# A trunk's TensorE order turned: small state-space products and transposes set between weight products, GELU by blocks

**Trace summary.** One profiled execution on the slowest core, in us unless ns is written; L12 is line 12 of the kernel. 1 busy time (PEld: TensorE's weight loads), 2 busy tenths in 40 slices (PEclk: granted clock), 3 DMA queues, 4 the chain that ended last, 5 costly groups with the idle time before them and its releaser, 6 DMA issues.

```text
span 1758.3 us, 23573 instructions
## 1 busy us (share of the span) xinstructions
PE 1669.2 (95%) x8126; PEld 1397.2 (79%) x8126; DVE 1310.8 (75%) x1031; ACT 1021.5 (58%) x827; POOL 456.0 (26%) x378
## 2 busy tenths in 40 slices
PE   6999999999992999999999999999999999999992
PEld 5799878888891788888888888888888888888881
DVE  5532632044636889998999899989999999999997
ACT  4212222042222777777777777777777777777771
POOL 4818996000013022112211221112211211131111
PEclk9979998599996999999999999999999999999995
DMA  5212122023263799999999999999999999999955
GB/s 197 74 47 95 53 81 87 0 87 144 96 245 135 289 366 376 372 365 364 382 372 361 372 375 365 370 375 367 368 370 370 372 373 366 370 372 372 364 207 244
DMA packets 75364, 481.84 MB, mean 274 GB/s; under 512 B 12832, under 2 KB 12960, under 8 KB 20096
## 3 DMA queue, kind: packets, MB, share of 16 engines
q1 hardware_dynamic: 62784, 454.40, 68.2%
q0 software_dynamic: 9808, 17.98, 2.8%
q10 hardware_dynamic: 2736, 8.97, 1.4%
HBM read 476.44 MB, written 20.97 MB: 283 GB/s over the span
## 4 chain that ended last, share of the span: by engine, by line
PE 86%; POOL 7%; DVE 4%; DMA 1%; issue 1%; ACT 1%; POOLq 0%; ACTq 0%; DVEq 0%
PE bank L1490 20%; PE bank L1491 20%; PE bank L1494 20%; PE bank L1275 10%; PE bank L1292 4%; PE bank L1482 2%; PE bank L1472 2%; PE bank L1478 2%; PE bank L1336 1%; DVE big L1232 1%; PE bank L1399 1%; PE bank L1397 1%; POOL big L575 1%; POOL ring L580 1%; POOL ring L579 1%
## 5 line engine op out<-in xcount | busy, mean ns | idle before, releaser
L1067 DVE TENSOR_TENSOR w_lo<-ring,w_hi 128x2048 fp32r<-128x2048 f32 x384 | 873.3, 2289 | 63.7 <-ACT w_hi L784 59.3
L784 ACT ACTIVATE w_hi<-ring 128x2048 fp32r<-128x2048 f32 x384 | 737.3, 1920 | 261.5 <-PE bank L1494 261.5
L1490 PE MATMUL bank<-w_hi,x_hi 128*128 128x512 f32 x1032 | 402.9, 390 | 0.2 <-DVE x_lo L1166 0.2
L1491 PE MATMUL bank<-w_hi,x_lo 128*128 128x512 f32 x1032 | 402.8, 390 | 0.0
L1494 PE MATMUL bank<-w_lo,x_hi 128*128 128x512 f32 x1032 | 276.2, 389 | 0.0
L1491 PEld LDWEIGHTS bank<-w_hi,x_lo 128*128 128x128 f32 x1032 | 193.9, 188 | 41.5
L1494 PEld LDWEIGHTS bank<-w_lo,x_hi 128*128 128x128 f32 x1032 | 193.8, 188 | 41.0
L1490 PEld LDWEIGHTS bank<-w_hi,x_hi 128*128 128x128 f32 x1032 | 194.1, 188 | 39.4 <-DVE x_lo L1166 0.7
L625 POOL DMA_INDIRECT y_rows<-big,put x32 | 32.9, 1027 | 689.4 <-ACT big L833 689.4
L1490 PE MATMUL bank<-w_hi,a_hi 128*128 128x512 f32 x512 | 202.1, 395 | 0.0
L1491 PE MATMUL bank<-w_hi,a_lo 128*128 128x512 f32 x512 | 199.4, 389 | 0.0
(11 more groups left out here) (288 smaller groups left out, 2188.0 us busy)
## 6 DMA issues: line engine op xcount, KB each, us to landing
ring<-we SPq DMA_DIRECT2D x389, 1024.0 KB, 6.9
ring<-wt SPq DMA_DIRECT2D x33, 1024.0 KB, 4.8
big<-y_rows SPq DMA_DIRECT2D x8, 1024.0 KB, 11.9
big<-x ACTq DMA_DIRECT2D x8, 512.0 KB, 6.7
h_rows<-big ACTq DMA_DIRECT2D x4, 512.0 KB, 5.5
out<-big SPq DMA_DIRECT2D x4, 512.0 KB, 3.2
big<-dmask SPq DMA_DIRECT2D x1, 1024.0 KB, 9.0
big<-h_rows,get POOLq DMA_INDIRECT x33, 9.7
```

Source lines behind the costliest of these rows:

```text
L784: act.activation(w_hi[hi_slot(s)], ring[:, ring_slot(s), :], ACT.Copy).then_inc(w_rounded, 1)
L1067: TT(w_lo[slot], ring[:, slot, :], w_hi[hi_slot(s)].bitcast(F32), ALU.subtract).then_inc(w_split, 1)
L1490: MM(dst, hi[:, k0 + k, :], w_h[:, k, :], start=(first and k == 0), stop=False)
L1491: MM(dst, lo[:, k0 + k, :], w_h[:, k, :], start=False, stop=False)
```

**Old kernel.**

- median of 3 runs: 1764.6 us (1760.22 to 1766.82)
- profiled execution: 1760.16 us, span 1758.3 us
- TensorE busy: 1669.2 us (95%)
- mean granted TensorE clock: 0.954
- trunk up to the routing, from the span's start: about 530 us
- TensorE idle ahead of ua, ahead of ub: 0.7 us, 1.9 us
- u, q, k and gates: one 128x512 product starts after another: 0.227 us at full clock, 0.43 us at half

**Computes.**

```python
h = rms_norm(x, norm_mix_g[layer])
proj = h @ w_in[layer]
u_s5, q, k, v, g_ret, gate_a, gate_b = jnp.split(proj, SPLIT_POINTS, axis=-1)
y_s5 = s5_mixer(u_s5, ...)          # state scan per group, + d_skip * u, z = gelu(y)
                                    # returns z * sigmoid(z @ w_glu + b_glu)
y_a = y_s5 @ w_branch_s5[layer]
q, k = rotary(q, positions), rotary(k, positions) * (RET_DK ** -0.5)
ret = head_group_norm(retention(q, k, v), ret_gn_g[layer])
y_b = (jax.nn.silu(g_ret) * ret) @ w_branch_ret[layer]
merged = jax.nn.sigmoid(gate_a) * y_a + jax.nn.sigmoid(gate_b) * y_b
x = x + merged @ w_out[layer]
x = x + moe_ffn(rms_norm(x, norm_ffn_g[layer]), ...)
```

**Patch.** The list of jobs and TensorE's program are reordered, and ScalarE's and VectorE's programs follow. q0 and q1 stand between u and ua, q2 between ua and ub. The kb products are issued inside k2 and k3, four float32 products (eight records) behind each of the 8 contraction blocks. xs follows v0 and v1. gb comes forward: gb0 behind ga; three small ys products (six records) behind each contraction block of gb1 to gb4; yc's transposes behind every second block of gb5 and gb6; yd's inside gb7. GELU and its rounding and splitting go by four blocks of 512 columns, and z waits for them block by block.

```diff
 _jobs("u", 4, "A")
+JOBS.extend([("q0", "V"), ("q1", "V")])
 _jobs("ua", BT, "A")
+JOBS.append(("q2", "V"))
 _jobs("ub", 4, "V")
-_jobs("q", HEADS, "V")
-_jobs("k", HEADS, "V")
+JOBS.extend([("q3", "V"), ("k0", "V"), ("k1", "V")])
 _jobs("hT", 8, "A")
-_jobs("kb", 2, "V")
-_jobs("xs", 4, "V")
+JOBS.extend([("k2", "V"), ("kb0", "V"), ("k3", "V"), ("kb1", "V")])
...
 _jobs("ga", KD, "A")
-_jobs("ys", 4, "V")
-_jobs("yc", BT, "A")
+JOBS.append(("gb0", "A"))
+for _i in range(4):
+    JOBS.extend([(f"gb{_i + 1}", "A"), (f"ys{_i}", "V")])
+JOBS.extend((f"yc{_i}", "A") for _i in range(4))
+JOBS.append(("gb5", "A"))
+JOBS.extend((f"yc{_i}", "A") for _i in range(4, BT))
+JOBS.append(("gb6", "A"))
 _jobs("yd", 4, "V")
-_jobs("gb", KD, "A")
+JOBS.append(("gb7", "A"))
...
-            step(act.activation(zT[:, :, :], zT[:, :, :], ACT.Gelu_apprx_tanh))
-            act.activation(z_hi[:, :, :], zT[:, :, :], ACT.Copy).then_inc(z_rounded, 1)
+            for c in range(4):
+                act.wait_ge(*emptied(f"yd{c}"))
+                step(act.activation(zT[:, c, :], zT[:, c, :], ACT.Gelu_apprx_tanh))
+                act.activation(z_hi[:, c, :], zT[:, c, :], ACT.Copy).then_inc(z_rounded, 1)
...
-            def channel_major(name, c0, rhs, k_tiles, first, jobs=None):
+            def channel_major(name, c0, rhs, k_tiles, first, jobs=None, aside=None):
...
-                    last.then_inc(bank_full, 1)
+                        if k == k_tiles - 1:
+                            last.then_inc(bank_full, 1)
+                        if aside:
+                            aside(m, k)
...
+            def taps(m, k):
...
+                for gp in (2 * k, 2 * k + 1):
+                    for n, (w, c) in enumerate(((pbr, s5in[:, 2, :]), (pbi, s5in[:, 1, :]))):
                         last = MM(b[:, gp * GRP:(gp + 1) * GRP],
...
+            for odd in range(2):
+                start(f"kb{odd}")
+                channel_major("k", C_K, hT, KD, None, range(2 + odd, 3 + odd), taps)
...
+            channel_major("gb", C_GB, hT, KD, None, range(1))
             pe.wait_ge(m0_ready, 1)
             pe.wait_ge(g_ready, 1)
             pe.wait_ge(scan_done, 1)
+            def outputs(m, k):
...
+                MM(b[:, col:col + NB], m0T[:, gg, :], ub[:, gg, :],
+                   start=True, stop=False)
+                MM(b[:, col + 1:col + NB], gre[p0:p0 + NS, gp, :, :].rearrange("p m c -> p (m c)"),
+                   xr[p0:p0 + NS, gp, 0:NB - 1], start=False, stop=False)
+                last = MM(b[:, col + 1:col + NB], gim[p0:p0 + NS, gp, :, :].rearrange("p m c -> p (m c)"),
+                          xi[p0:p0 + NS, gp, 0:NB - 1], start=False, stop=True)
...
             for i in range(4):
...
+                start(f"ys{i}")
+                channel_major("gb", C_GB, hT, KD, None, range(i + 1, i + 2), outputs)
...
+            channel_major("gb", C_GB, hT, KD, None, range(5, 7), by_block)
...
+            channel_major("gb", C_GB, hT, KD, None, range(7, 8), by_channel)
+            channel_major("z", C_GLU, (z_hi, z_lo), 4, lambda k: (z_split, k + 1))
```

More of the change, by code:

```diff
@@ L101 @@
 _jobs("u", 4, "A")
+JOBS.extend([("q0", "V"), ("q1", "V")])
 _jobs("ua", BT, "A")
+JOBS.append(("q2", "V"))
 _jobs("ub", 4, "V")
-_jobs("q", HEADS, "V")
-_jobs("k", HEADS, "V")
+JOBS.extend([("q3", "V"), ("k0", "V"), ("k1", "V")])
 _jobs("hT", 8, "A")
-_jobs("kb", 2, "V")
-_jobs("xs", 4, "V")
+JOBS.extend([("k2", "V"), ("kb0", "V"), ("k3", "V"), ("kb1", "V")])
 for _h in range(HEADS):
     JOBS.extend([(f"v{2 * _h}", "A"), (f"v{2 * _h + 1}", "A")])
+    if _h == 0:
+        _jobs("xs", 4, "V")
     if _h:
@@ L701, in _ @@
                     round_chunk_t(C_U + c // 2 + 2)
+            round_chunk_t(C_Q + 2)
             for r in range(BT):
@@ L705, in _ @@
                                ACT.Copy).then_inc(act_emptied, 1)
-            for n in range(C_Q + 2, C_V + 2):
-                round_chunk_t(n)
+            round_chunk_t(C_Q + 3)
+            round_chunk_t(C_K + 2)
             for i in range(8):
@@ L716, in head_std @@
                 act.activation(mv[:, :, 2], mv[:, :, 1], ACT.Sqrt).then_inc(gn_std, 1)
+            round_chunk_t(C_K + 3)
             act.wait_ge(*emptied("k3"))
@@ L739, in _, with gate_b, state_rows @@
                     round_chunk_t(C_GA + k // 2 + 2)
-            for r in range(BT):
+            def gate_b(k):
+                act.wait_ge(*full(f"gb{k}"))
+                act.activation(sigb[:, k, :], bk(f"gb{k}")[:, :], ACT.Sigmoid).then_inc(act_emptied, 1)
+                if k in (1, 3, 5):
+                    round_chunk_t(C_GB + k // 2 + 2)
+            def state_rows(r):
                 act.wait_ge(*full(f"yc{r}"))
@@ L744, in _ @@
                                ACT.Copy).then_inc(act_emptied, 1)
-            act.wait_ge(*emptied("yd3"))
+            for k in range(5):
+                gate_b(k)
+            for r in range(4):
+                state_rows(r)
+            gate_b(5)
+            for r in range(4, BT):
+                state_rows(r)
+            gate_b(6)
+            for c in range(4):
+                act.wait_ge(*emptied(f"yd{c}"))
+                step(act.activation(zT[:, c, :], zT[:, c, :], ACT.Gelu_apprx_tanh))
+                act.activation(z_hi[:, c, :], zT[:, c, :], ACT.Copy).then_inc(z_rounded, 1)
             act.dma_start(b2_s, b2).then_inc(moe_in, 16)
             act.dma_start(gvec, g_ffn.partition_broadcast(P)).then_inc(gf_in, 16)
-            step(act.activation(zT[:, :, :], zT[:, :, :], ACT.Gelu_apprx_tanh))
-            act.activation(z_hi[:, :, :], zT[:, :, :], ACT.Copy).then_inc(z_rounded, 1)
             act.wait_ge(*emptied("rT7"))
@@ L753, in _ @@
                     .then_inc(gated_rounded, 1)
[L754 to L758, removed]
+            gate_b(7)
+            round_chunk_t(C_GB + 5)
             for c in range(4):
@@ L935, in _, with token_blocks, taps @@
                 split_chunk_t(n)
[L936 to L939, removed]
+            def token_blocks():
+                for i in range(4):
+                    dve.wait_ge(*full(f"ub{i}"))
+                    dve.tensor_copy(ub[:, 8 * i:8 * i + 8, :].rearrange("p g j -> p (g j)"),
+                                    bk(f"ub{i}")[:, :]).then_inc(dve_emptied, 1)
+            def taps(odd):
+                dve.wait_ge(*full(f"kb{odd}"))
+                dve.tensor_copy(k7.rearrange("p (g o c) -> p g o c", o=2, c=GRP)[:, :, odd, :],
+                                bk(f"kb{odd}")[:, 0:GP * GRP].rearrange("p (g c) -> p g c", g=GP))\
+                    .then_inc(dve_emptied, 1)
             dve.wait_ge(rope_act, 2)
@@ L952, in _ @@
                     TT(dst[:, h, :], rot_a, rot_b, ALU.add).then_inc(dve_emptied, 1)
+                    if (name, h) == ("q", 2):
+                        token_blocks()
+                    if (name, h) in (("k", 2), ("k", 3)):
+                        taps(h - 2)
                     if h % 2:
                         split_chunk_t(c0 + h // 2 + 2)
[L955 to L959, removed]
             for i in range(4):
@@ L1006, in _, with split_z @@
                                 bk(f"ys{i}")[:, :].rearrange("p (g j) -> p g j", g=8)).then_inc(dve_emptied, 1)
+                if i % 2 == 0:
+                    split_chunk_t(C_GB + i // 2 + 2)
+            split_chunk_t(C_GB + 4)
+            by_r = lambda ap: ap.rearrange("p (j r) -> p r j", r=BT)
+            def split_z(c):
+                dve.wait_ge(z_rounded, c + 1)
+                TT(z_lo[:, c, :], zT[:, c, :], z_hi[:, c, :].bitcast(F32), ALU.subtract).then_inc(z_split, 1)
             for c in range(4):
                 dve.wait_ge(*full(f"yd{c}"))
-                by_r = lambda ap: ap.rearrange("p (j r) -> p r j", r=BT)
                 STT(by_r(zT[:, c, :]), by_r(uT[:, c, :]), prm("d_skip", c),
@@ L1012, in _ @@
                     ALU.mult, ALU.add).then_inc(dve_emptied, 1)
-            dve.wait_ge(z_rounded, 1)
-            TT(z_lo[:, :, :], zT[:, :, :], z_hi[:, :, :].bitcast(F32), ALU.subtract).then_inc(z_split, 1)
+                if c:
+                    split_z(c - 1)
+            split_z(3)
             for h in range(2):
@@ L1018, in _ @@
                 TT(gs_lo[:, v, :], gs[:, v, :], gs_hi[:, v, :].bitcast(F32), ALU.subtract).then_inc(gated_split, 1)
-            for n in range(C_GB + 2, C_GLU + 2):
-                split_chunk_t(n)
+            split_chunk_t(C_GB + 5)
             for c in range(4):
@@ L1266, in channel_major @@
                 for m in jobs or range(sum(1 for j, _ in JOBS if j.rstrip("0123456789") == name)):
-                    if m % per == 0:
-                        w_h, w_l = chunk(c0 + m // per, k_tiles)
+                    w_h, w_l = chunk(c0 + m // per, k_tiles)
                     b = start(f"{name}{m}")
@@ L1305, in _ @@
             channel_major("u", C_U, hT, KD, lambda k: emptied(f"xT{k}"))
+            channel_major("q", C_Q, hT, KD, None, range(2))
             pe.wait_ge(*emptied("u3"))
```

(64 more changed lines are left out.)

**Outcome.** Change in run time: -0.53%.

| | before | after |
|---|---|---|
| median of 8 runs | 1762.41 us (1759.46 to 1768.11) | 1754.36 us (1749.09 to 1761.52) |
| ratio | | 0.9947, 95% interval 0.9929 to 0.9964 |
| span of the profiled execution | 1758.3 us | 1755.1 us |
| mean granted TensorE clock | 0.954 | 0.961 |

A forecast was written before the change was run, and what follows sets the result against it. TensorE was taken as the bound, busy throughout but slowed to half clock by small products. 34 us off its path less 4 given back made 30 us, forecasting 1736 us, between 1724 and 1758.

The forecast's parts named there:

- keep the clock full: In both mixed stretches, weight products between the small ones, about 0.68 us of dense work a block, were expected to hold full clock.
- The strongest case against the forecast: Half clock stays in mixed stretches, slowing 144 k and gb weight products, 29 us: about 1790 us; slower by over 0.5%: 0.08.
- kb's gain: The 16-column products, 21.9 us before, mostly at clock 0.50, would cost about 15 us at full clock, 7 less.
- The output products: The 32 groups, 50.7 us before, would cost 32 x 0.95 = 30.4 us between weight products at full clock, 20 less.
- The transposes back: Transposes at half clock before the change would lose 2 us.
- Idle time and slow starts at ua, ub and q: The idle time ahead of ua and ub (2.6 us) and the slow start of q behind it (1.2) would go.
- The 1 us forecast behind kb: About 1 us behind kb would go from TensorE's path.
- GpSimd's chain: Its 171 us recurrence from kb to the output products would start some 11 us earlier; the 0.5 us wait goes, none arises.
- What GELU by blocks gives back: GELU, rounding and split come at gb's end: z waits 1 to 3 us, yb another 1 to 2; 4 given back.

**Why the prediction was wrong.**

It was wrong in size: 29 us forecast, 8 measured. Point by point, with the trace of one execution of the changed kernel, which is 3.2 us shorter than that of the kernel before:

- **The main cause: the mixed k2/k3 stretch lost the full clock.** The step that failed said that weight products between the small ones "keep the clock full", and it said so for both mixed stretches. It held for one. With eight 16-column records behind each 0.68 us of weight products the granted clock fell to half (1.2 GHz) in the fourth block and stayed there for 48 us; the transposes hT, the weight jobs k2 and k3 and the 16-column products kb took 52.8 us against 36.4 before, a loss of 16.4 where 7 were to be gained. A block took 1.88 us before the fall and 3.40 after it; sixteen at 1.88 would have been 30.1 us, and they took 49.4, so the clock cost 19.3. The small products had been at half clock before, which was cheap as they do little; now 48 weight products shared it. With the kb products alone put back into a stretch of their own and all else kept, the kernel took 1743.3 us, 20.2 less than before the change (ratio 0.9882) and 11.1 less than the changed kernel, and v0, the job behind the stretch, began 16.6 us sooner; the two traced executions differ by 15.3 us, and lie 2.6 us above and 1.6 below their medians; why the changed kernel's executions spread over 12 us no trace shows. That the composition of the block decides was tried from both sides: more dense work beside the same 16-column products kept the clock at 1.00 and made the stretch shorter (41.7 us for more work, against 49.4), and twice as many output products to a block brought the clock down where it had held, though there behind an idle time of 0.68 us. The strongest case against the forecast was named in it, a half-dense stretch that stays at half clock, and given 8% as a whole for both stretches; it should have been weighed for each stretch by itself.
- **kb's gain was too large at full clock as well.** Forecast were 15 us for the 16-column products. Sixteen blocks of 1.88 us less the weight products' 10.9 leave 19.2, which is 2.7 less than the 21.9 it took alone, not 7; the kernel with more dense work, where the clock stayed full, leaves 20. The rate behind the 15, 37 records in 4 us at clock 1.00, holds for kb by itself, though it was read from a window that began with 1.15 us of other work: from 102 to 106 us the kernel before has 38 of its records at clock 1.00. What the forecast left out is the change from one kind of product to the other. At full clock the eight records took 0.99 us (91.26 to 92.25), where that rate gives 0.84, and the three weight products 0.89 (90.37 to 91.26) instead of 0.68: 0.36 a block, some 6 us in sixteen.
- **The output products: right; the transposes behind them gave nothing.** Set between weight products at full clock the output products were to gain 20 us. Measured were 20.2 for gb, ys, yc and yd together, of which ys and gb1 to gb4 give 72.5 - 52.5 = 20.0. The transposes back, yc and yd, forecast at 2, gave about 0.2. The Trainium skill, in "TensorE: Matmul & The Clock Gate", section "What's actually happening", has the slow level as the default, which activity releases. For the output products the trace agrees: by themselves they ran at 0.50, between weight products at 1.00. In the stretch with kb it does not come out so, and the measurement decides: TensorE was busy for 4.00 of 4 us there too, and the clock went to 0.50.
- **Idle time and slow starts at ua, ub and q: right.** The waits and the slow start between the first jobs were to go. Forecast 3.8 us, measured 3.5 up to hT. The 1 us forecast behind kb did not come, since v0 still starts at half clock (v0 and xs 17.6 us against 17.2).
- **GpSimd's chain: no wait arose, by luck.** Forecast was that GpSimd starts 11 us earlier and is done before TensorE reaches the output products. It started 13 us later, behind the slow stretch with kb, and that held TensorE up just as much. Its work from kb to the output products took 175.7 us (170.9 before) and ended at 311.9, TensorE was there at 314.1, 2 us behind it. Where TensorE was there first (with more dense work at kb, or with hT behind kb), a wait of 4.1 us came, and behind it the whole second stretch ran at half clock. A wait of 7.5 us made on purpose, by four more clearings on GpSimd, cost 48.6 us in all over the kernel with kb alone (1791.9 against 1743.3): 7.5 of waiting, the rest for the most part in the clock, at 94 us for the stretch against 52.5 (the two ran at different times; the kernel before was 3.4 us slower beside the first). With the same clearings and the dense job gb0 moved behind the wait the kernel took 1757.5 us.
- **What GELU by blocks gives back: smaller than forecast.** Splitting GELU was to cost 4 us in waits of z and yb; from the start of z to that of yb it took 1.2 us longer, of which z waited 0.46 for its fourth block and yb 0.15. Another 1.0 between the scores and ga and 1.5 in the routing were not forecast, and no run here looked into them.

Without the clock's loss at kb the forecast's sum, 30 us, would still have been some 10 too high by the median of the kernel with kb alone, which is 20.2 us below the kernel before: 7 of it are kb's term, which that kernel does not have.

**What to carry to other kernels.**

Small products set between dense ones can save the half clock they cause alone, or spread it to the dense ones; which of the two it was hung on what stood in a block, so each mixed stretch has to be looked at by its granted clock, not by TensorE's busy share, and where the mixture brings the clock down, the small products are better left together in one cheap stretch (here 11.1 us by the medians). Going from one kind to the other and back has a price of its own, 0.36 us a block for kb here. Ahead of a mixed stretch there should be no wait, or a dense job behind the wait: here moving one job of 24 weight products to the other side of a wait was worth 34 us. The Trainium skill's "TensorE: Matmul & The Clock Gate", section "HAM oscillation — how this bites in real kernels", advises for a loop that waits for transfers to do all the contraction tiles of one row tile before the wait, so that the engine stays warm. The runs here agree that a wait ahead of short work costs the clock (93 us for the mixed stretch behind 4.1 us of waiting, against 52.5 without), and it was the dense job behind the wait, not the one ahead of it, that brought it back.

**What the runs showed of the hardware.**

- The granted clock can fall without any idle time: TensorE was busy for 4.00 of 4 us in every window of the stretch of k2, k3 and kb, in which it fell from 1.00 to 0.50.
- The same mixture of weight and output products ran at either level. Entered at 1.00 without a wait ahead it took 1.64 us a block for 32 blocks; entered behind an idle time of 4.09 or 7.54 us it took 2.94 us a block for 93 and 94 us, and the clock did not come back before it was over. Dense products alone brought it back: v0 after 4.4 us (135.97 to 140.41), gb0 after 5, gb3 after 3.2.
- A wait of a few us does not always bring the clock down. Ahead of ga, TensorE came back to dense products from 3.47 us of idle time at 1.00 in the kernel with kb alone, but in the two kernels with the longer GpSimd chain, behind 3.25 and 3.40 us, its clock went to 0.50 and was full again only 5 and 6 us after the restart. So times of one kernel can lie far apart: one kernel with a wait of about 4 us ahead of the mixture gave 1752.1 us once and 1790.8 to 1791.2 three times.
